# Two transformer blocks on one core: where the second product of the latent heads stands in its slot

### What is the reference?

```python
def mla_attention(c_q, c_kv, k_rope, positions, q_norm_g, kv_norm_g, w_uq, w_ukv):
    ...
    q = q * (MLA_QK_DIM ** -0.5)
    kv = (rmsnorm_2(c_kv, kv_norm_g) @ w_ukv).reshape(B, S, MLA_HEADS, MLA_NOPE_DIM + MLA_V_DIM)
    k_nope, v = kv[..., :MLA_NOPE_DIM], kv[..., MLA_NOPE_DIM:]
    ...
    def one_block(q_blk):
        s = jnp.einsum('bqhd,bkhd->bhqk', q_blk, k).astype(jnp.float32)
        p = jax.nn.softmax(s, axis=-1).astype(v.dtype)
        return jnp.einsum('bhqk,bkhd->bqhd', p, v)
```

### What was edited?

In `Latents` the second product of slot s is issued as the last thing in the slot, behind projection, maxima, rows and normalization, still ahead of the scores of the next slot. `Fox` keeps it second. The order of steps that the semaphores count on TensorE's line changes in the same way. The matmuls themselves, their operands, buffers and waits are the same.

```diff
-            HEADS, PROJ, MAX, OUT = 8, 2, 4, 6
+            HEADS, PROJ, MAX, OUT, EARLY = 8, 2, 4, 6, True
...
-                    if 0 <= s < G:
+                    if self.EARLY and 0 <= s < G:
                         steps_p.append(f"pv{s}")
...
+                    if not self.EARLY and 0 <= s < G:
+                        steps_p.append(f"pv{s}")
...
-                    if 0 <= s < G:
-                        n, j = self.tiles[s]
...
+                    if self.EARLY:
+                        self.second(pe, s)
                     self.pe_prep(pe, s, u0)
...
                         p.did(ins, f"bc{n}")
-
+                    if not self.EARLY:
+                        self.second(pe, s)
+
+            def second(self, pe, s):
+                a, v, p, G = self.a, self.v, self.p, self.n_tiles
+                if 0 <= s < G:
+                    n, j = self.tiles[s]
+                    u, kt, h = self.units[n], self.units[n].tiles[j], n // 2
+                    if j == 0:
+                        if n >= 2:
+                            v.wait(pe, f"on{n - 2}")
+                        else:
+                            self.out_first(pe, n)
+                    v.wait(pe, f"lo{s}")
+                    final = j == len(u.tiles) - 1
+                    hi, lo = self.PTh[:, s % 2, kt.at:HALF], self.PTl[:, s % 2, kt.at:HALF]
+                    o = self.OUT + n % 2
+                    nc.tensor.matmul(ps[0:65, o, kt.at:HALF], self.Vh[:, kt.kt, h, :], hi, start=j == 0, stop=False)
+                    nc.tensor.matmul(ps[0:64, o, kt.at:HALF], self.Vl[:, kt.kt, h, :], hi, start=False, stop=False)
+                    p.did(nc.tensor.matmul(ps[0:65, o, kt.at:HALF], self.Vh[:, kt.kt, h, :], lo, start=False, stop=final), f"pv{s}")
...
-            MX_AT, ROW_AT = ((-7, -6, -5, -4), (0, 1, 2, 3)), (-2, 5)
+            MX_AT, ROW_AT, EARLY = ((-7, -6, -5, -4), (0, 1, 2, 3)), (-2, 5), False
```

### What does the profiler show before the change?

One profiled execution on the slowest core, in us unless ns is written; L12 is line 12 of the kernel. 1 busy time (PEld: TensorE's weight loads), 2 busy tenths in 40 slices (PEclk: granted clock), 3 DMA queues, 4 the chain that ended last, 5 costly groups with the idle time before them and its releaser, 6 DMA issues.

```text
span 3420.5 us, 39355 instructions
## 1 busy us (share of the span) xinstructions
PE 3112.1 (91%) x14844; PEld 2518.7 (74%) x14844; DVE 1256.5 (37%) x1397; ACT 945.6 (28%) x1437; POOL 1079.1 (32%) x857
## 2 busy tenths in 40 slices
PE   5999999899889999998996788899999999889987
PEld 4788777688677888876786555579777877768866
DVE  2452566411121000003435666630556566641112
ACT  2221455311111000001123455530444344420111
POOL 1314111244333444433442100035333332334432
PEclk9869999999999999999998799999999999889999
DMA  3102000211221111112112000023322222231122
GB/s 114 31 10 76 25 22 25 80 46 46 95 90 37 46 48 48 46 52 81 45 55 80 13 13 13 13 73 102 102 56 74 77 68 71 62 129 49 46 93 79
DMA packets 101421, 199.42 MB, mean 58 GB/s; under 512 B 13761, under 2 KB 30913, under 8 KB 100801
## 3 DMA queue, kind: packets, MB, share of 16 engines
q1 hardware_dynamic: 61344, 111.70, 11.2%
q10 hardware_dynamic: 39968, 86.18, 7.5%
HBM read 153.80 MB, written 31.46 MB: 54 GB/s over the span
## 4 chain that ended last, share of the span: by engine, by line
PE 80%; DVE 11%; ACT 5%; issue 2%; DMA 1%; POOL 1%; ACTq 0%; DVEq 0%; POOLq 0%; SPq 0%
PE ps L286 30%; PE ps L268 14%; PE ps L302 12%; PE ps L1434 7%; PE ps L824 3%; PE ps L855 1%; PE ps L1727 1%; PE ps L840 1%; ACT ps L764 1%; DVE mla_ptl L788 1%; PE ps L842 1%; PE ps L841 1%; DVE norm_xn L385 1%; PE ps L1146 1%; DVE htl L397 1%
## 5 line engine op out<-in xcount | busy, mean ns | idle before, releaser
L2387 POOL TENSOR_TENSOR wh<-raw,zeros 128x512 fp32r<-128x512 f32 x426 | 462.5, 1086 | 2281.9 <-PE ps L286 718.3
L2389 POOL TENSOR_TENSOR wl<-raw,wh 128x512 fp32r<-128x512 f32 x426 | 616.3, 1447 | 33.4
L286 PE MATMUL ps<-hth,wh 128*128 128x512 f32 x1216 | 483.5, 398 | 9.8 <-ACTq L174 9.8
L286 PE MATMUL ps<-hth,wl 128*128 128x512 f32 x1216 | 482.6, 397 | 0.0
L286 PE MATMUL ps<-htl,wh 128*128 128x512 f32 x1216 | 482.4, 397 | 0.0
L268 PE MATMUL ps<-wh,hth 128*128 128x512 f32 (+3 forms) x832 | 310.2, 373 | 39.8 <-DVEq L244 29.0
L268 PE MATMUL ps<-wl,hth 128*128 128x512 f32 (+3 forms) x832 | 307.9, 370 | 0.0
L268 PE MATMUL ps<-wh,htl 128*128 128x512 f32 (+3 forms) x832 | 307.7, 370 | 0.0
L286 PEld LDWEIGHTS ps<-hth,wh 128*128 128x128 f32 x1216 | 229.5, 189 | 67.0 <-ACTq L174 10.9
L286 PEld LDWEIGHTS ps<-hth,wl 128*128 128x128 f32 x1216 | 229.6, 189 | 56.2
L286 PEld LDWEIGHTS ps<-htl,wh 128*128 128x128 f32 x1216 | 229.3, 189 | 56.5
(11 more groups left out here) (387 smaller groups left out, 5566.8 us busy)
## 6 DMA issues: line engine op xcount, KB each, us to landing
raw<-in_stream_dram SPq DMA_DIRECT2D x426, 256.0 KB, 2.6
dil_stg<-dil_stg ACTq DMA_DIRECT2D x96, 128.0 KB, 2.4
vd_dram<-dil_stg ACTq DMA_DIRECT2D x8, 768.0 KB, 4.4
dil_sz<-vd_dram ACTq DMA_DIRECT2D x12, 512.0 KB, 4.3
norm_x<-in_x_dram ACTq DMA_DIRECT2D x8, 512.0 KB, 7.6
heads_raw<-heads_dram ACTq DMA_DIRECT2D x8, 512.0 KB, 7.9
norm_x<-in_x_dram ACTq DMA_DIRECT2D x1, 4096.0 KB, 13.5
x_dram<-norm_x ACTq DMA_DIRECT2D x8, 512.0 KB, 5.6
```

Source lines behind the costliest of these rows:

```text
L286: ins = nc.tensor.matmul(ps[:, bank + half, :], w[:, j % 2, c:c + P], a[:, k, HALF * half:HALF * half + HALF], start=first and q == 0, sto ...
L2387: nc.gpsimd.tensor_tensor(wh[:, s, :], raw[:, s, :], zeros[:].to_broadcast([P, HALF]), ALU.add).then_inc(w_hi, 1)
L2389: nc.gpsimd.tensor_tensor(wl[:, s, :], raw[:, s, :], wh[:, s, :], ALU.subtract).then_inc(w_split, 1)
```

### How long did it take before?

| | before |
|---|---|
| median of 3 runs | 3418.84 us (3418.55 to 3420.47) |
| profiled execution | 3422.3 us |
| its span | 3420.5 us |
| TensorE matmul busy | 3112.1 us, 91% |
| VectorE busy | 1256.5 us, 37% |
| ScalarE busy | 945.6 us, 28% |
| chain that ended last, by engine | PE 80%, DVE 11%, ACT 5%, issue 2% |

### What did the forecast say?

TensorE was taken as busiest in the latent heads' stage, but with semaphore waits also setting the time. Savings of 0.8 and 0.1 against losses of 0.7 and 0.4 us lost 0.2 to 0.3 us a head, 2 us in all: 3421 us, range 3408 to 3433.

### Faster or slower?

| | before | after |
|---|---|---|
| median, 7 runs each | 3420.47 us | 3432.73 us |
| lowest to highest | 3416.66 to 3420.83 us | 3428.26 to 3436.89 us |
| profiled execution's span | 3420.5 us | 3430.4 us |
| TensorE matmul busy | 3112.1 us | 3109.4 us |
| VectorE, ScalarE busy | 1256.5, 945.6 us | 1251.6, 945.6 us |

A forecast was written before the change was run, and what follows sets the result against it.

The forecast's parts named there:

- No gain was forecast: Latent-head stage: filling the second product's 25.9 us of waits was judged offset by other waits, about 2 us lost in all.
- The product on the path at the key projection: Mid-head: the key projection's start doesn't move and the second product now comes after it, 0.7 us lost a head.
- hence the upper end: Ahead of the key projection: longer unbroken idling could lower TensorE's granted clock for longer; no size, only the range's upper end.
- the head of 42.7 us that the prediction followed: The one latent head, 42.7 us long, on which the gains and losses a head were worked out.
- a time within 0.2%: Whole kernel: time within 0.2% of before, chance 0.54; faster by over 0.2% had 0.20, slower 0.26.
- Where TensorE computes only maxima beside the scores: Slots with maxima alone: the product behind their wait for VectorE delays the next scores, about 0.4 us lost by head's end.
- an earlier copy of the row of maxima and no wait in the next head's first slot: Head's first slot and row copy two slots before its end: wait filled, copy earlier, about 0.8 us saved.
- the query's arrival: Where the query arrives in a head: 0.1 us saved.

### Why was the prediction wrong?

**Main cause.** The change moved the second product of a latent head (the three matmuls with V) behind the next head's key projection, which waits for VectorE. That wait became 4.14 us in one piece instead of 1.36 + 1.60 us around the product. In the profiled executions TensorE then ran at its 1.2 GHz level behind the wait in all seven heads that prepare a next one, instead of in four, and had the product, 0.70 us at the full clock, to do there as well. Moving the product last only in the two of a head's 16 slots that hold the key projection gave the whole loss (3432.46 us, ratio 1.0047). Extra matmuls of no use inside the wait raised the granted clock of the stage from 0.93 to 1.00 and took the changed kernel from 1.0042 of before to 0.998. That is 0.62% of the time regained; the same remedy in the order of before regained 0.28% (0.9972). So of the 0.42% by which the change is slower, 0.34 goes with the clock, and 0.08 stays with the order when the clock is held (each ratio has an interval of some 0.11 points either way).

**What was right.** No gain was forecast although 25.9 us of the second product's waits lay in the open: they fell to 4.5 us, and the waits of other work took their place and 10.4 us more. The product on the path at the key projection was put at 0.7 us a head. With the clock held by extra matmuls, key projection to the scores three slots on took 4.99 us in one head of the changed order against 4.33 us in the same head of the order of before: 0.66 us.

**The step that failed: the clock was left out of the sum.** The prediction said that longer idling ahead of the key projection could lower the clock for longer, "hence the upper end", and gave it no price, although the trace of before held one. Its heads had 41.1 to 41.2 us between key projections without the fall and 42.7 to 44.0 us with it, so a fall cost 1.4 to 2.8 us; the head of 42.7 us that the prediction followed was one with a fall. Three more falls in seven heads at that price make 4 to 8 us, and the sum would have come to 3425 to 3429 us instead of 3421. In the profiled executions the falls cost about 14.4 us after and 8.1 us before (key projection to the scores three slots on, against the same order with the clock held): 6.3 us more. The measured 3432.73 us lay inside the range, but the kernel is slower by 0.42% where a time within 0.2% was called likeliest.

**Terms that were mis-sized.** Where TensorE computes only maxima beside the scores, the loss was put at 0.4 us by the head's end. With the clock held, the scores of the five slots around them took 13.03 us against 11.66 in the same head: 1.37 us. The product, put behind the maxima's wait for VectorE, delays the next scores, and those waits come to 13.4 us in the stage against 2.9. The gains, an earlier copy of the row of maxima and no wait in the next head's first slot, were put at 0.8 us, with 0.1 at the query's arrival; they came to 0.56 us in the slot with the row copy and 0.74 us from there to the next key projection. The two errors nearly cancel: with the product early at the key projection, last elsewhere and the clock held, a head took 41.21 us, against 41.15 in the order of before. So the order alone costs 0.75 us a head, nearly all of it at the key projection, and not 0.2 to 0.3.

**How much is the clock.** In the profiled executions, from the first head's key projection to the next stage's first matmul, the changed order takes 346.35 us with the clock held and the old one 341.41 us: 4.9 us. Without the extra matmuls the same stretch grew by 10.9 us (360.81 against 349.94 us), which leaves about 6 us for the clock. By medians the order's part is smaller, 1.7 us, with intervals that overlap and do not exclude 4.9. The longer waits go with the order: over six heads TensorE stood idle 45.4 us after and 37.3 us before, and with the clock held, the extra matmuls counted as idle at 0.23 us each, an estimated 45.4 and 37.1 us. What the clock cost shows in busy time.

**What fell on the way.** A first explanation tied the fall of the clock to the single long wait. With the product early again at the key projection and last elsewhere, there were two waits, 1.64 and 1.61 us where before had 1.36 and 1.60, and still all seven heads of the profiled execution fell; this kernel took 3425.59 us, and with extra matmuls 3408.19 us. So a single long wait is not needed for the fall. Whether the 0.28 us more in the first wait matters, and why the kernel before is spared in three of seven heads with waits equal to 0.02 us in each, was not shown. The Trainium skill, "TensorE: Matmul & The Clock Gate", Part 1, describes the lower rate as the default state, which activity releases. The falls behind the waits and their absence with the waits filled agree (granted clock of the stage 0.93 against 1.00). The Trainium skill, same page and part, also says that the number of slow matmuls varies between runs of one kernel. Here it varied between the heads of one execution (nine matmuls in 2.13 to 3.90 us), and no run shows the cause.

### What carries over to other kernels?

When work is moved out of a wait, ask first which other wait it then stands behind: a product that filled a gap ahead of a late operand becomes work on the path behind that operand. Where a trace shows the same stretch at both granted clocks, take the difference (here 1.4 to 2.8 us a head) as the price of one more fall and put it in the sum, not in the range. Judge an order with the clock held as well; here that turned a difference of 12.3 us into 1.7 us by the medians, and one of 10.9 us into 4.9 us in the profiled stage.

### What was unexpected of the hardware?

Matmuls with no use made both kernels faster. Eleven of them a head in the waits of the old order took it to 0.9972 of its time (0.9961 to 0.9984); TensorE then kept 2.4 GHz through the stage (granted clock 1.00 instead of 0.97), and a head lasted 41.15 us instead of 42.58. And the same two waits, 1.36 and 1.60 us, were followed by the 1.2 GHz level in four heads of one execution and not in three others, at a difference of 1.4 to 2.8 us a head.
